# Sample attention of a decoder step: keys turned on VectorE in 32x32 blocks, values read in 2 KB runs, five page slots

**Profile.** One profiled execution on the slowest core, in us unless ns is written; L12 is line 12 of the kernel. 1 busy time (PEld: TensorE's weight loads), 2 busy tenths in 40 slices (PEclk: granted clock), 3 DMA queues, 4 the chain that ended last, 5 costly groups with the idle time before them and its releaser, 6 DMA issues. The chain is left out here.

```text
span 1575.7 us, 39099 instructions
## 1 busy us (share of the span) xinstructions
PE 1435.0 (91%) x16225; PEld 929.3 (59%) x16225; DVE 461.9 (29%) x1045; ACT 385.0 (24%) x933; POOL 275.5 (17%) x352
## 2 busy tenths in 40 slices
PE   3899999977787898899999967999999999999995
PEld 2675555564566676667775554555555555555552
DVE  1102675654574442431112253111111111111113
ACT  3112325431434524440001231111111111111113
POOL 0000323631012000000100001222222222222223
PEclk8899999985899999999999988999999999999997
DMA  9774111123009988886210065999999999999934
GB/s 337 286 267 161 54 54 54 54 81 87 7 14 276 302 302 266 258 281 238 70 54 0 27 278 221 372 383 382 371 359 372 382 389 381 387 395 373 370 150 180
DMA packets 129009, 365.37 MB, mean 232 GB/s; under 512 B 13899, under 2 KB 55117, under 8 KB 119894
## 3 DMA queue, kind: packets, MB, share of 16 engines
q1 hardware_dynamic: 116278, 342.41, 58.7%
q0 software_dynamic: 12640, 21.71, 4.9%
HBM read 358.53 MB, written 22.41 MB: 242 GB/s over the span
## 5 line engine op out<-in xcount | busy, mean ns | idle before, releaser
L1476 PE MATMUL bank<-arena 128*32 128x256 f32 x6336 | 356.5, 381 | 1.3 <-DVE arena L2132 0.8
L1476 PEld LDWEIGHTS bank<-arena 128*32 128x32 f32 x6336 | 203.3, 110 | 136.6 <-issue 3.6
L1496 PE MATMUL bank<-arena 128*32 128x256 f32 x3168 | 184.6, 381 | 0.0
L1021 PE MATMUL bank<-arena 128*128 128x512 f32 x320 | 141.2, 595 | 0.0
L1496 PEld LDWEIGHTS bank<-arena 128*32 128x32 f32 x3168 | 96.2, 110 | 64.4
L606 POOL DMA_INDIRECT y_rows<-arena,cur_s x99 | 98.6, 996 | 76.1 <-issue 47.7
L908 ACT ACTIVATE arena<-bank 128x128 f32<-128x128 f32 x99 | 27.5, 278 | 325.9 <-PE bank L1476 325.9
L2147 DVE COPY arena<-bank 128x128 f32<-128x128 f32 x99 | 28.9, 292 | 257.4 <-PE bank L1484 257.4
L1021 PEld LDWEIGHTS bank<-arena 128*128 128x128 f32 x320 | 59.4, 190 | 68.5 <-issue 67.9
L2141 DVE TENSOR_TENSOR arena<-arena,bank 128x128 f32<-128x128 f32 x99 | 28.1, 284 | 239.1 <-ACT arena L908 239.1
L516 POOL TENSOR_TENSOR arena<-arena 128x512 f32<-128x512 f32 (+1 forms) x28 | 44.2, 1582 | 199.3 <-ACT arena L690 197.9
(11 more groups left out here) (352 smaller groups left out, 1825.7 us busy)
## 6 DMA issues: line engine op xcount, KB each, us to landing
arena<-in_w_gate_dram SPq DMA_DIRECT2D x33, 2048.0 KB, 8.0
arena<-in_w_up_dram SPq DMA_DIRECT2D x33, 2048.0 KB, 13.2
arena<-in_w_down_dram SPq DMA_DIRECT2D x33, 2048.0 KB, 13.2
arena<-in_cache_k_dram SPq DMA_DIRECT2D x128, 256.0 KB, 4.0
arena<-in_cache_v_dram SPq DMA_DIRECT2D x128, 256.0 KB, 3.7
arena<-in_w_ada_dram SPq DMA_DIRECT2D x12, 2048.0 KB, 11.4
arena<-in_w_in_dram SPq DMA_DIRECT2D x9, 2048.0 KB, 9.2
arena<-in_w_in_dram SPq DMA_DIRECT2D x16, 256.0 KB, 5.6
```

Source lines behind the costliest of these rows:

```text
L1021: ins = MM(ps[in_bank[u]][0:rows(v), :], hT[:, k, v * P:v * P + rows(v)], w[:, k, :], start=(k == 0), stop=(k == KD - 1))
L1476: ins = MM(ps[2 + q % 2][ROWS * m:ROWS * m + ROWS, 0:256], xgT[par][:, k, ROWS * q:ROWS * q + ROWS], w[:, :, k, P * m:P * m + P], start=(k ...
L1496: ins = MM(ps[6 + q % 2][ROWS * m:ROWS * m + ROWS, 0:256], hid[q][:, ROWS * k:ROWS * k + ROWS], w[:, k, DQ * m:DQ * m + DQ], start=(k == 0 ...
```

**Old kernel.**

- time, median of 3 (lowest to highest): 1579.08 us (1578.8 to 1579.78)
- the profiled execution: its own time, its span: 1577.52 us, 1575.7 us
- TensorE matmuls busy, share of the span: 1435.0 us, 91%
- VectorE busy: 461.9 us, 29%
- ScalarE busy: 385.0 us, 24%
- moved by DMA: 365.37 MB, mean 232 GB/s
- 620 to 660 us: TensorE busy, granted clock, DMA share, GB/s: 36.16 us of 40, 1.00, 0.81, 256
- 660 to 700 us: the same: 34.65 us of 40, 1.00, 0.86, 272
- 780 to 820 us: the same: 39.85 us of 40, 1.00, 0.15, 53

**Task.**

```python
page_mean = cache_k.astype(F32).mean(axis=2)
blk_mean = page_mean[page_table[:, :n_full * ppb]].reshape(n, n_full, ppb, h, dh).mean(axis=2)
blk_score = jnp.einsum('nhtd,nbhd->nhtb', qf, blk_mean)
_, idx = lax.top_k(blk_score, k_sel)
...
ks = cache_k[phys, hi].astype(F32).reshape(n, h, t, k_sel * MOBA_BLOCK, dh)
vs = cache_v[phys, hi].astype(F32).reshape(n, h, t, k_sel * MOBA_BLOCK, dh)
scores.append(jnp.einsum('nhtd,nhtkd->nhtk', qf, ks))
...
p = jax.nn.softmax(jnp.concatenate(scores, axis=-1), axis=-1)
```

**Modification.** VectorE turns the keys where they lie, in 32x32 blocks (`turn_keys`, two instructions of 128x2048 a chunk). The scores read them in the slot, by matmuls of 32 rows instead of 64, in two turns, and the slot is let go after the scores. The queries and the sample's new keys are spread to fit, by 32 copies instead of 16. A value chunk is now eight pages of one sequence, two neighbouring pages of rows to a run of 2 KB instead of 1 KB in DRAM. Pages turn through five slots; the fifth lies where the turned keys were kept.

```diff
-TURNS = (2, 1, 3, 0)
+PAGE_TURNS = (2, 1, 3, 0, 6)
...
-        ring = [part(arena, ringA + s * CHUNK, CHUNK) for s in range(6)]
+        ring = [part(arena, ringA + s * CHUNK, CHUNK) for s in range(6)] + [part(arena, XR + 1024, CHUNK)]
...
-        qz = part(arena, BQ, NSEQ, BH, 32)
-        keyT = [part(arena, XR + 1024 + 2048 * n, 4, 512) for n in range(2)]
+        qz = part(arena, BQ, NSEQ, 2, 2, 32)
+        kz = part(arena, BQ + 1024, 2, 2, NSMP)
...
-        slots = list(HEAD_SLOTS) + [TURNS[n % 4] for n in range(len(plan) - len(HEAD) - 5)]
-        slots += [TURNS[n] for n in (0, 1, 2, 3, 1)]
-        filled, taken = [0] * 6, [0] * 6
+        slots = list(HEAD_SLOTS) + [PAGE_TURNS[n % 5] for n in range(len(plan) - len(HEAD) - 5)]
+        slots += [3, 0, 2, 1, 0]
+        filled, taken = [0] * 7, [0] * 7
...
-            vals = ring[slot].rearrange("p (n h c) -> p n h c", n=2, h=BH)
+            vals = ring[slot].rearrange("p (h c) -> p h c", h=BH)
             for n in range(2):
-                j = (2 * p + n) * 16 + 4 * c
+                j = (2 * p + n) * 16 + 4 * c if kind == "k" else (2 * p + c // 2) * 16 + 8 * (c % 2) + 4 * n
...
-                        eng.dma_start(vals[q:P:4, n], page.rearrange("o h (i r) d -> i (o h) (r d)", r=4)).then_inc(fill[slot], 16)
+                        eng.dma_start(vals[4 * n + q:P:8], page.rearrange("o h (i r) d -> i (o h) (r d)", r=8)).then_inc(fill[slot], 16)
...
+                if what == ("k", 1, 0):
+                    sp.wait_ge(ob_r, PT_)
...
-            def take_keys(s_, n):
-                for hp in range(2):
-                    act.wait_ge(key_mm, 7 * s_ + 4 * n + (0, 2)[hp] + 1)
-                    if s_:
-                        act.wait_ge(qks, s_)
-                    act.activation(keyT[n][:, hp], ps[hp][:, :], ACT.Copy).then_inc(keyA, 1)
-
...
             def take_scores(p, c):
-                act.wait_ge(qks, 4 * p + c + 1)
+                act.wait_ge(qks, 8 * p + 2 * c + 2)
                 for k in range(2):
-                    for a in range(2):
-                        at = 8 * a + 2 * c + k
-                        act.activation(S[p % 2][:, c, a::2].rearrange("p r (i b g) -> p b g r i", b=2, g=2)[:, k],
-                                       ps[4 + 2 * a + c % 2][:, 0:256].rearrange("p (b g r i) -> p b g r i", r=2, b=2, g=2)[:, k],
-                                       ACT.Copy,
-                                       accum_out=bs16[p % 2][:, at:at + 1])
+                    at = 2 * c + k
+                    act.activation(half_of(p, c // 2).rearrange("p r (i b g) -> p b g r i", b=4, g=2)[:, at % 4],
+                                   ps[4 + 2 * k + c % 2][:, 0:256].rearrange("p (g r i) -> p g r i", g=2, r=8),
+                                   ACT.Copy, accum_out=bs8[p % 2][:, at:at + 1])
                     act.drain().then_inc(ss_ev, 1)
 
...
-                        take_keys(4 * p + c, 0)
-                        if c:
-                            take_scores(p, c - 1)
-                        take_keys(4 * p + c, 1)
                         if p and c >= 2:
                             exps(p - 1, 4 * c - 8, 4 * c - 4)
-                    take_scores(p, 3)
+                        take_scores(p, c)
...
-            def turn_keys(p, c):
-                s_ = 4 * p + c
-                if c == 0 and p >= 2:
-                    free_banks(4 * (p - 1))
-                slot, f, _u = where[("k", p, c)]
-                pe.wait_ge(fill[slot], f)
-                keys = ring[slot].rearrange("p (n q c) -> p n q c", n=2, q=4)
-                for n in range(2):
-                    for hp in (0, 2, 1, 3):
-                        if s_ or n:
-                            pe.wait_ge((keyA, keyD)[hp // 2], 4 * s_ + 2 * n + hp % 2 - 1)
-                        for hi in range(2):
-                            for lo in range(2):
-                                ins = TR(ps[hp][:, 256 * lo + hi:256 * lo + 256:2],
-                                         keys[:, n, hp, P * (2 * hi + lo):P * (2 * hi + lo + 1)], ident)
-                        if n == 0 or hp < 3:
-                            ins.then_inc(key_mm, 1)
-                ins.then_inc(used[slot], 1)
-
             def score(p, c):
-                s_ = 4 * p + c
-                pe.wait_ge(keyA, 4 * s_ + 4)
-                pe.wait_ge(keyD, 4 * s_ + 4)
+                s_, slot = 4 * p + c, where[("k", p, c)][0]
+                pe.wait_ge(key_t, 2 * s_ + 2)
                 if s_ >= 2:
                     pe.wait_ge(ss_ev, 2 * (s_ - 1))
                 if c == 0 and p:
...
                     pe.wait_ge(accA, p - 1)
                 if c == 1 and p >= 2:
                     pe.wait_ge(accD, p - 1)
-                for h4 in range(4):
-                    for a in range(2):
-                        for n in range(2):
-                            for hh in range(2):
-                                h, r0, rr = 4 * hh + h4, 32 * (2 * n + hh), slice(64 * a, 64 * a + 64)
-                                ins = MM(ps[4 + 2 * a + c % 2][r0:r0 + 32, 0:256], qz[rr, 2 * p + n, h, :],
-                                         keyT[n][rr].rearrange("p q (r c) -> p (q r) c", r=2)[:, :, 32 * h:32 * h + 32],
-                                         start=(h4 == 0), stop=(h4 == 3), skip_group_check=True)
-                ins.then_inc(qks, 1)
+                keys = ring[slot].rearrange("p (n q r d j) -> p n q r d j", n=2, q=4, r=8, d=2)
+                for turn in range(2):
+                    if turn:
+                        pe.wait_ge(qks, 2 * s_ + 1)
+                    for hh in range(2):
+                        for dc in range(2):
+                            for n in range(2):
+                                for b in range(4):
+                                    k, rr, r0 = (b + turn) % 2, slice(32 * b, 32 * b + 32), 32 * (2 * n + b // 2)
+                                    ins = MM(ps[4 + 2 * k + c % 2][r0:r0 + 32, 0:256], qz[rr, 2 * p + n, hh, dc, :],
+                                             keys[rr, n, 2 * k:2 * k + 2, :, dc, 16 * hh:16 * hh + 16].rearrange("p q r j -> p (q r) j"),
+                                             start=(turn + hh + dc == 0), stop=(turn + hh + dc == 3), skip_group_check=True)
+                    ins.then_inc(qks, 1)
 
             def key_phase(p):
                 for c in range(4):
-                    turn_keys(p, c)
+                    score(p, c)
+                    pe.wait_ge(qks, 8 * p + 2 * c + 2)
+                    pe.sem_inc(used[where[("k", p, c)][0]], 1)
                     if c == 0 and p >= 2:
                         pe.wait_ge(ss_ev, 8 * p)
                         fold_outputs(ps[5])
-                    score(p, c)
                 pe.wait_ge(ss_ev, 2 * (4 * p + 3))
-                for h4 in range(4):
-                    for n in range(2):
-                        for hh in range(2):
-                            h, r0 = 4 * hh + h4, 32 * (2 * n + hh)
-                            rr = slice(64 * (h % 2), 64 * (h % 2) + 64)
-                            ins = MM(ps[4 + 2 * (h % 2)][r0:r0 + 32, 0:NSMP], qz[rr, 2 * p + n, h, :], kT[rr, h // 2, SEQ:T],
-                                     start=(h4 < 2), stop=(h4 > 1), skip_group_check=True)
+                for hh in range(2):
+                    for dc in range(2):
+                        for n in range(2):
+                            for b in range(4):
+                                rr, r0 = slice(32 * b, 32 * b + 32), 32 * (2 * n + b // 2)
+                                ins = MM(ps[4 + 2 * (b % 2)][r0:r0 + 32, 0:NSMP], qz[rr, 2 * p + n, hh, dc, :], kz[rr, hh, dc, :],
+                                         start=(hh + dc == 0), stop=(hh + dc == 2), skip_group_check=True)
                 ins.then_inc(nw_mm, 1)
 
...
-                if p == 3:
-                    free_banks(12)
+                if p:
+                    free_banks(4 * p)
...
-                    pe.wait_ge((sTA, sTD)[c % 2], 2 * p + c // 2 + 1)
+                    n, half = c // 2, c % 2
+                    pe.wait_ge(sTA, 2 * p + half + 1)
+                    pe.wait_ge(sTD, 2 * p + half + 1)
                     slot, f, _u = where[("v", p, c)]
                     pe.wait_ge(fill[slot], f)
-                    vals = ring[slot].rearrange("p (n h c) -> p n h c", n=2, h=BH)
-                    for n in range(2):
+                    vals = ring[slot].rearrange("p (h a c) -> p h a c", h=BH, a=2)
+                    for a in range(2):
                         for h in range(BH):
                             r0, e = 32 * (h % 4), 2 * n + h // 4
                             ins = MM(ps[6 + n][r0:r0 + 32, 256 * (e % 2):256 * (e % 2) + 256],
-                                     PT[:, c, n * BH + h].rearrange("p r t -> p (r t)"), vals[:, n, h, :], start=(c == 0 and h < 4), stop=False, skip_group_check=True)
```

(76 more changed lines are left out.)

**Forecast.** TensorE was taken to set the sample attention's time, and VectorE its hand-over. +3 us in each of the last two key phases and +2 in the first two gave about +8, taken as +6.5: 1585.5 us, range 1572 to 1602.

**After the run.** Run time went up by 2.1%.

The changed kernel takes 1613.7 us (median of 4 runs, 1603.96 to 1618.86), before 1578.94 us in the same runs: the ratio is 1.0214, interval 1.0165 to 1.0263. That is 35 us slower. The profiled execution took 1612.98 us, span 1611.1 us; both profiles have 33 expert jobs and the same matmuls there, so the time was lost ahead of them. TensorE is done with the last values at 738.4 us before and at 771.5 us after, 33.1 of the 35.4 us between the two spans.

A forecast was written before the change was run, and what follows sets the result against it.

The forecast's parts named there:

- No wait there is for a page, so the 2 KB runs and the fifth slot find little to shorten: Third key phase of the sample attention, 33.7 us: its TensorE waits for no page, so the loads gain little; no size given.
- Value phases stay as they are: Value phases of the sample attention: no change in time, so nothing for them in the sum.
- VectorE's chain: Last two key phases: VectorE's turning, fold, block choice, then scores, new tokens and normalising run serially, 36.7 us against 33.7.
- +3 us on each of the last two: Last two key phases: each grows from 33.7 to 36.7 us by VectorE's serial work.
- turns of 2.2 us: VectorE's turning of keys: 2.2 us for 2048 elements, estimated from copies at about 1.03 ns an element; 4.4 us a chunk.
- a chunk's scores of 3.9: TensorE's scores of a key chunk: 1.96 us become about 3.9, and 4.3 with the wait between the two turns.
- +2 on the first two together: First two phases: about +2 us together, with 32 spreading copies in place of 16, which took 5.6 us while TensorE waited.
- The sum of 36.7 us: One late key phase: chunks 17.8, fold 2.3, choosing blocks 4.8 and 2.7, start 0.8, scores 4.3, new tokens 1.2, normalising 2.8.
- the +8 of the sum: Whole kernel: about +8 us from the key phases, taken as +6.5 because some copy and score estimates are high.
- The clock: TensorE: when emptier it may also be granted a lower clock; no size given.
- The way to the other side: Turn at twice the rate, or scores down to 2.5 us with cheap spreading copies: phases shorten some 7 us, kernel 1572 us.

**Why the prediction was wrong.**

The forecast was 1585.5 us, 1572 to 1602, slower with a chance of 0.60; measured were 1613.7 us.

- **The main cause.** In the changed kernel each page of values goes to 16 partitions, every eighth one, instead of 32, every fourth, and values then load at little more than half the rate that the DMA engines reach when full. With the value loads of before put back alone, the kernel took 1588.4 us instead of 1613.7: 25 of the 35 us. In the kernel before, those loads alone cost 13 us (1591.65 us). It is not the run of 2 KB: with runs of 2 KB to 128 partitions it took 1588.6 us. It is which partitions are written at a time: four transfers in a row write only partitions whose number has one value of bit 2, and the next four the other; sent in turn, same places and same runs, they took 1596.1 us (before 1582.8 in that call), and with 16 adjacent partitions 1658.9 in a single run. While the first value phase's pages loaded and the DMA engines were full, they moved 216 GB/s in the changed kernel, 289 with the transfers in turn, 180 with adjacent partitions and 377 with all 128; the changed kernel's own key pages, to 128 partitions, moved at 387. From 500 to 740 us the traces have the DMA engines at a share of 1.00 and 245 GB/s, against 0.85 and 279 before, down to 202 to 211 GB/s in two key phases.
- By the Trainium skill (SBUF — State Buffer, Door 1: The DMA port swizzle), a partition's port is set by bits 2 to 4 and 6 of its number. By that rule the change's transfer reaches 8 of 16 ports, that of before all 16, 16 adjacent partitions 4. The Trainium skill gives 435 GB/s for 16 ports there, so half of it, an estimate, is 218; the 216 GB/s of the first value phase, and the 202 to 211 GB/s of the key phases at a full share, agree. With adjacent partitions 140 GB/s were measured from 700 to 740 us and not a quarter of 435; neighbouring transfers there go to other ports and may overlap, which was not measured.
- **The step that failed.** "No wait there is for a page, so the 2 KB runs and the fifth slot find little to shorten", and "Value phases stay as they are": I asked only whether faster loads would help, and took the new loads to be at least as fast. That TensorE waits for no page says nothing of what slower loads do. I also never looked at which partitions they write, where the diff has 4n+q::8 in place of q::4.
- **How it reached TensorE.** Not as waits for pages, but as late instructions and a lower clock. In the changed kernel TensorE stood for 12.9 us where the profile shows no releaser, in the middle of its matmuls; with the old value loads 1.4 us of that were left. With added transposes that nobody reads it grew to 30.5 us with the change's loads, and was about 2 us with the old ones. In the changed kernel every one of these waits ends 1.4 to 1.7 us after a packet of 16 KB of the instruction queue has been moved, by the same DMA engines as the pages; from 500 to 740 us such a packet took 1.33 us (median) in the changed kernel and 0.96 before. By this timing TensorE waits there for its next instructions. Beside that, its matmuls of the sample attention were busy for 227.5 us with the change's loads and 217.2 with the old ones, the same records at a granted clock of 0.89 and 0.93: 10 us more. Value phases, which I had left as they are, took 36.8 to 38.7 us instead of 34.8 for the first three.
- **VectorE's chain: right for the last two key phases, a little low, and a term too many.** I put +3 us on each of the last two, from turns of 2.2 us, a chunk's scores of 3.9 (4.3 with the wait between the two turns), and choosing blocks between them, and +2 on the first two together. A turn took 2.28 us and the scores of a chunk 4.03 us at full clock. With the value loads of before, the third and the fourth took 37.9 and 38.0 us instead of 33.7, and with TensorE kept busy too 36.1 and 36.5; the first two took 65.9 us together, from TensorE's last work ahead of them to the turning of the probabilities, as before. (The sum of 36.7 us has 17.8 us for four chunks of 4.4, which make 17.6.) So the +8 of the sum are close to what the kernel with the old value loads shows, 9.9 us over the 1578.5 us of before in the same call, but as +8.5 and 0 and not as +6 and +2, and some 4 of them are the clock. The spreading copies took 10.1 us in place of 5.6.
- **The clock: named, but left out of the sum.** In the last two key phases TensorE waits 5 us at the start and 5 us before the third chunk. The granted clock was 0.50 from 584 to 588 us after such a wait (the half, 1.2 GHz, where before had the full 2.4 GHz from 500 to 740 us), and scores took 5.4 to 6.7 us instead of 4.0. With the waits filled by transposes nobody reads, and the old value loads, the kernel took 1584.1 instead of 1588.4 us: 4.3 us. With the change's loads, filling the waits gained nothing (1618.1 us), as the added instructions came late in their turn.
- The way to the other side that I named, scores overlapping down to 2.5 us, didn't come: 128 records took 4.03 us, twice the 1.96 us of 64 before. So matmuls of half the depth on the same number of tiles gave no more overlap.

By the runs, then, the 35 us are about 25 for the value loads (in late instructions and lost clock), 4 for the clock that the waits for VectorE cost by themselves, and 5 to 6 for VectorE's chain with the rest of the change. The fifth slot was not tried by itself; whatever it gives or takes is in those 5 to 6 us.

**What to carry to other kernels.**

When a diff changes the SBUF side of a transfer, list the partition numbers that one transfer, and the few in flight with it, write; runs in DRAM that are twice as long came here with half the write rate, 216 instead of 387 GB/s. A queue with slack is no reason to leave a load uncosted: look at the DMA share and the GB/s together, as a share of 1.0 at a lower rate is a queue that has become slow, and it may show up as idle time of an engine that waits for none of those bytes, as its instructions come by the same DMA engines. Work moved from an engine that overlaps it to one that has a serial chain is paid at that chain, and once more in the clock of the engine that now waits.

**What the runs showed of the hardware.**

- The rate of a load depends on its set of partitions and not only on their number. 256 KB pages in runs of 2 KB, with full DMA engines, moved at 377 GB/s (128 partitions), 216 (16, every eighth, halves one after the other), 289 (the same, in turn), 180 (16 adjacent). They landed in 4.3, 7.7, 6.6 and 16.5 us, by the medians of these kernels; what a transfer queues behind counts in that, as the second kind took 11.6 us in the kernel before.
- TensorE's instructions come in packets of 16 KB by the same DMA engines, and when these are full, TensorE can stand without a releaser until 1.3 to 1.8 us after such a packet: in the ten kernels 46 of the 50 waits without a releaser from 470 to 810 us end so, and the other four are of 0.66 us, at the start of a key phase of the kernels that turn keys on TensorE. It depends on what it runs as well: 12.9 us of such waits at a DMA share of 1.00 in the changed kernel, but 1.0 us at 1.07 in the kernel before with the same value loads; 1.4 us at 0.81 in the changed kernel with the old value loads, none at 0.85 in the kernel before, and 52 us at 1.04 in the kernel with adjacent partitions.
- The DMA share of a window went up to 1.09, so it is not a strict fraction; at a share of 1.04 to 1.07 the rate was 377 GB/s or 216, so a full share says nothing of the rate.
- Scores on 32x32 tiles took 31.5 ns a matmul record (4.03 us for 128), those on 64x32 tiles 30.6 ns (1.96 us for 64).
